# Decoder step: staged sigmoids, the sums of unit 30 and two units' weight sums change their place

## The diff under test

It moves operations between places of the same engine's order, and eight weight sums from VectorE to GpSimd; no arithmetic changes. ScalarE stages each of the first two sigmoids of a `pb` unit behind the copy of a product instead of ahead of it. In unit 30, VectorE does the sum of slot 1 ahead of normalizing row 1, and the gating of row 0 and normalizing of row 2 come after the subtraction of slot 4; the swish of row 0 moves on ScalarE accordingly. GpSimd does the weight sums for units 37 and 41, which VectorE did in units 36 and 40. The load of the first old halves stands earlier in the DMA order of unit 40.

```diff
--- before.py
+++ after.py
@@ -789,6 +789,8 @@
                 if kind == "pa" and i:
                     load_old(i)
 
+                if u == NPB:
+                    load_old(0)
                 if ahead:
                     load_rb21(u + 2)
                 if u == 0:
@@ -839,8 +841,6 @@
                     load_ga(6)
                 if n == 8:
                     spill_ya(6)
-                if u == NPB:
-                    load_old(0)
                 if kind == "pb" and i < 3:
                     load_sgb(3 * i + 3)
 
@@ -930,6 +930,25 @@
                 raw, s0, s1 = w_step(v, n)
                 G.tensor_tensor(wop[:, s0:s1, 1, :], raw, f(wop[:, s0:s1, 0, :]), ALU.subtract).then_inc(wlo, 1)
 
+            def pool_weight_sum(v, n):
+
+                u1, u3 = u13[v % 2][:, 0, :], u13[v % 2][:, 1, :]
+                if n == 0:
+                    pool.wait_ge(rb11_in, 16 * (v + 1))
+                    pool.wait_ge(u13_in[v % 2], u13_at(v))
+                    pool.wait_ge(wlo, w_at(v - 2, 3))
+                    pool.wait_ge(usum, usum_at(v - 1, 3))
+                else:
+                    pool.wait_ge(usum, usum_at(v, n - 1))
+                if n == 1:
+                    pool.wait_ge(rb22_in, 16 * (v + 1))
+                    pool.wait_ge(wlo, w_at(v - 1, 2))
+                if n == 3:
+                    pool.wait_ge(rb21_in, 16 * (v + 1))
+                    pool.wait_ge(wlo, w_at(v - 1, 5))
+                out, x, y = ((u1, rb11, u3), (u2, u1, rb22), (u3, u3, rb22), (u4, u2, rb21))[n]
+                G.tensor_tensor(out, x, y, ALU.add).then_inc(usum, 1)
+
             for n in range(4):
                 w_lo(0, n)
 
@@ -943,16 +962,24 @@
 
             for u in range(1, NU):
                 v = u + 1
+                sums = u in (NZ, NPB)
                 if u > 1:
                     w_lo(u, 5)
+                if sums:
+                    pool_weight_sum(v, 0)
                 if v < NU:
                     w_lo(v, 0)
                 if v < VSUM:
                     u3_sum(v)
+                if sums:
+                    pool_weight_sum(v, 1)
                 if v < NU:
                     w_lo(v, 1)
                 if v < VSUM:
                     u4_sum(v)
+                if sums:
+                    pool_weight_sum(v, 2)
+                    pool_weight_sum(v, 3)
                 if v < NU:
                     w_lo(v, 2)
                 if v + 1 < VSUM:
@@ -1322,6 +1349,8 @@
                 if u == NPB - 1:
                     x_high(2, 0)
                 first_product(u)
+                if kind == "pb":
+                    stage_sigmoids(i, 0)
                 if u == 1:
                     x_high(0, 4)
                     w_hi(1, 5)
@@ -1377,12 +1406,8 @@
                 if more and not w2_last:
                     w_hi(v, 2)
                 act_first(u)
-                if kind == "pb":
-                    stage_sigmoids(i, 1)
                 if n == 1:
                     mean_row(2)
-                if n == 5:
-                    norm_swish(0)
                 if n == 2:
                     square_row(2)
                 if n == 3:
@@ -1399,11 +1424,14 @@
                     x_high(1, 6)
                 if u == NPB:
                     x_high(2, 6)
+                if kind == "pb":
+                    stage_sigmoids(i, 1)
                 if more and w2_last:
                     w_hi(v, 2)
                 if more:
                     w_hi(v, 3)
                 if n == 5:
+                    norm_swish(0)
                     norm_swish(1)
                     norm_swish(2)
                 if n == 6:
@@ -1440,8 +1468,6 @@
                     w_hi(v, 5)
                 if n == 4:
                     std_row(2)
-                if more and UNITS[v][0] == "pb":
-                    stage_sigmoids(UNITS[v][1], 0)
 
             merged_late(0)
             merged_late(1)
@@ -1661,6 +1687,8 @@
                     dve.wait_ge(rb11_in, 16 * (v + 1))
                     dve.wait_ge(u13_in[v % 2], u13_at(v))
                     dve.wait_ge(wlo, w_at(v - 2, 3))
+                    if v > VSUM:
+                        dve.wait_ge(usum, usum_at(v - 1, 3))
                     if v - 2 < VSUM:
                         dve.wait_ge(a2, 16 * (v - 2))
                 else:
@@ -1857,8 +1885,6 @@
                     add_square(3)
                 if n == 4:
                     add_square(6)
-                if n == 5:
-                    normalize_c(1)
                 if u == NZ - 1:
                     x_sum(1, 1)
                     x_low(1, 0)
@@ -1867,13 +1893,13 @@
                     x_low(2, 0)
                 if u == NZ:
                     x_low(1, 4)
-                    weight_sum(u + 1, 0)
                 if u == NPB:
                     x_low(2, 4)
-                    weight_sum(u + 1, 0)
 
 
                 c11(u)
+                if n == 5:
+                    normalize_c(1)
                 if u == 1:
                     x_low(0, 5)
                 if u == NZ:
@@ -1897,9 +1923,6 @@
                     center(6)
                 if n == 4:
                     add_square(7)
-                if n == 5:
-                    gate_c(0)
-                    normalize_c(2)
                 if n == 6:
                     gate_c(2)
                     normalize_c(4)
@@ -1929,13 +1952,13 @@
                 if u == NPB:
                     x_low(2, 6)
                 after_c22(u)
-                if u in (NZ, NPB):
-                    for step in (1, 2, 3):
-                        weight_sum(u + 1, step)
                 if kind == "short":
                     sample_a(i)
                 if spread:
                     conv_a(cb, steps[1], steps[2])
+                if n == 5:
+                    gate_c(0)
+                    normalize_c(2)
                 if n == 8:
                     gate_c(7)
                 if u == NZ - 1:
```

## The program it belongs to

```python
z = rmsnorm(h, norm_g)
proj = jnp.einsum('btd,de->bte', z, w_in)           # 1024 -> 9216 columns
a_val, a_glu, a_gate, b_h, b_c, b_b, b_gate, m_a, m_b = jnp.split(proj, SPLIT_IDX, axis=-1)
u_a = a_val * jax.nn.sigmoid(a_glu)
c_a, new_buf_a = causal_dwconv(buf_a, u_a, conv_a_w)  # width 31
c_a = layernorm(c_a + conv_a_b, ln_a_g, ln_a_b)
y_a = jax.nn.silu(c_a) * jax.nn.silu(a_gate)
u_b = b_c * b_h
c_b, new_buf_b = causal_dwconv(buf_b, u_b, conv_b_w)  # width 3
y_b = b_b * c_b * jax.nn.silu(b_gate)
merged = (jax.nn.sigmoid(m_a) * jnp.einsum('btc,cd->btd', y_a, w_pa)
          + jax.nn.sigmoid(m_b) * jnp.einsum('btc,cd->btd', y_b, w_pb))
h = h + jnp.einsum('btd,de->bte', merged, w_out)      # then a final rmsnorm
```

## Baseline

| | before |
|---|---|
| median of 3 runs | 1066.88 us (1065.69 to 1069.13) |
| the profiled execution | 1073.57 us, span 1071.7 us |
| TensorE matmul (PE) busy | 1029.4 us, 96% of the span |
| VectorE (DVE) busy | 828.3 us, 77% |
| ScalarE (ACT) busy | 472.4 us, 44% |
| GpSimd (POOL) busy | 512.9 us, 48% |
| granted TensorE clock, mean | 0.991 |

### Its profile

The page is one execution under the profiler, slowest core; times in us unless marked ns, Lnnn a source line. Parts: engine busy times, 40 slices in busy tenths (PEclk is TensorE's granted clock), DMA queues, the critical chain, the costliest instruction groups (busy, mean ns, idle before and its releaser), DMA issues. The chain is left out here.

```text
span 1071.7 us, 19851 instructions
## 1 busy us (share of the span) xinstructions
PE 1029.4 (96%) x7948; PEld 1001.4 (93%) x7948; DVE 828.3 (77%) x906; ACT 472.4 (44%) x725; POOL 512.9 (48%) x369
## 2 busy tenths in 40 slices
PE   5898999999999999999999999899998999999997
PEld 5898999999999999999999999899998999998885
DVE  6779989899898989999896575875595398765533
ACT  7752443433444343344334556457463355232311
POOL 3155665656656565565664554345573445420000
PEclk9999999999999999999999999999999999999999
DMA  8675756666665675666557455574945836455321
GB/s 269 162 167 143 180 143 161 171 146 163 168 169 145 153 180 136 173 162 170 139 147 231 147 175 173 184 255 164 307 150 166 278 109 208 146 201 177 118 80 40
DMA packets 183535, 181.03 MB, mean 169 GB/s; under 512 B 9135, under 2 KB 145455, under 8 KB 182404
## 3 DMA queue, kind: packets, MB, share of 16 engines
q1 hardware_dynamic: 168468, 152.50, 44.2%
q0 software_dynamic: 14976, 27.27, 14.2%
HBM read 118.46 MB, written 35.00 MB: 143 GB/s over the span
## 5 line engine op out<-in xcount | busy, mean ns | idle before, releaser
L2040 PE MATMUL pp<-xop,wop 128*128 128x262 f32 (+1 forms) x7224 | 894.6, 286 | 23.2 <-DVE big L1690 7.1
L2040 PEld LDWEIGHTS pp<-xop,wop 128*128 128x128 f32 x7224 | 887.4, 190 | 28.3 <-issue 24.8
L931 POOL TENSOR_TENSOR wop<-ring,wop 128x512 fp32r<-128x512 f32 (+1 forms) x256 | 436.9, 1713 | 397.5 <-ACT wop L998 390.2
L998 ACT ACTIVATE wop<-ring 128x512 fp32r<-128x512 f32 (+1 forms) x262 | 181.6, 700 | 227.4 <-PE pp L2040 217.6
L1588 DVE SCALAR_TENSOR_TENSOR big<-big,cst 128x513 f32<-128x513 f32 x112 | 110.5, 987 | 0.8
L2200 PE MATMUL pp<-xop,wop 128*128 128x512 f32 x384 | 89.2, 394 | 0.0
L2200 PEld LDWEIGHTS pp<-xop,wop 128*128 128x128 f32 x384 | 72.0, 188 | 16.8
L1599 DVE SCALAR_TENSOR_TENSOR spare<-big,tap_sum,spare 128x512 f32<-128x512 f32 x112 | 83.8, 748 | 0.3
L1588 DVE SCALAR_TENSOR_TENSOR spare<-big,cst,spare 128x512 f32<-128x512 f32 x112 | 83.6, 747 | 0.0
L1690 DVE TENSOR_TENSOR big<-big,pp 128x524 f32<-128x524 f32 (+1 forms) x43 | 29.9, 696 | 52.8 <-PE pp L2040 50.6
L1677 DVE TENSOR_TENSOR ring<-ring 128x512 f32<-128x512 f32 x68 | 64.6, 990 | 0.2 <-DMA ring<-in_w_pb_dram 0.2
(11 more groups left out here) (128 smaller groups left out, 715.9 us busy)
## 6 DMA issues: line engine op xcount, KB each, us to landing
ring<-in_w_in_dram SPq DMA_DIRECT2D x222, 256.0 KB, 3.4
ring<-ring POOLq DMA_DIRECT2D x104, 256.0 KB, 4.4
big<-c_spill SPq DMA_DIRECT2D x16, 516.0 KB, 5.2
big<-yb_spill SPq DMA_DIRECT2D x5, 1032.0 KB, 8.4
big<-ya_spill SPq DMA_DIRECT2D x5, 1032.0 KB, 9.4
m_spill<-big SPq DMA_DIRECT2D x16, 262.0 KB, 4.3
yb_spill<-big SPq DMA_DIRECT2D x8, 516.0 KB, 5.3
c_spill<-big SPq DMA_DIRECT2D x8, 516.0 KB, 4.5
```

Source lines behind the costliest of these rows:

```text
L931: G.tensor_tensor(wop[:, s0:s1, 1, :], raw, f(wop[:, s0:s1, 0, :]), ALU.subtract).then_inc(wlo, 1)
L998: A.activation(wop[:, s0:s1, 0, :], raw, ACT.Copy).then_inc(whi, 1)
L2040: last = T.matmul(out, wop[:, s, wp, P * k:P * (k + 1)], xop[s][:, xp, k, n * ch:n * (ch + 1)], start=(s in FRESH and k == 0 and m == 0), ...
```

## Expected

With the matrix engine busy 96%, the change could win no more than the gaps it closes: 4.5 + 2.5 + 2.4 + 2.3 = 11.7 us, less about 1.7 us for new waits, 10 us off 1066.9; 1057 us predicted, range 1053 to 1062.

## Measured

The kernel now needs 0.71% less time.

| | before | after |
|---|---|---|
| median of 4 runs | 1068.01 us (1065.69 to 1069.53) | 1060.12 us (1059.14 to 1060.90) |
| ratio to before | | 0.9929, 95% interval 0.9909 to 0.9949 |
| the profiled execution | 1073.57 us, span 1071.7 us | 1060.90 us, span 1059.1 us |
| TensorE matmul busy | 1029.4 us, 96% | 1023.5 us, 97% |
| VectorE busy | 828.3 us | 827.0 us |

The kernel became 7.9 us faster; 10 us were forecast. The two profiled spans differ by more, 12.6 us, because 4.75 us of it arise before the change acts: the first column-sum matmul of unit 29 starts at 655.87 us before and at 651.12 us after. All kernels run the same code up to there, and their traces scatter from 650.55 to 655.87 us.

What follows compares the result with a forecast made beforehand.

Steps and rivals of the forecast that it cites:

- Unit 30: Gaps of 1.06 us (fourth product's copy) and 3.78 us (slot 4's subtraction) should both go; about 4.5 us back.
- Unit 36: Copy's 1.63 us wait behind a staged sigmoid and the next gap of 0.97 us; about 2.5 us back.
- Unit 37: The 1.62 us gap, ended by a store queued behind a weight load waiting for GpSimd, was expected to stay.
- Unit 38: The 2.36 us gap, first product's copy behind a sigmoid whose load lands late, should go; 2.4 us in the sum.
- Unit 41: The 2.35 us gap, waiting for merges of old halves, should go through their earlier load; 2.3 us in the sum.
- The strongest way to the other side: Units 36 and 40: late low weight parts from GpSimd add some 6 us each, ending about 1069 us; slower 0.04.

## Review

### Why the prediction came out right, and which of its terms missed

The main cause of the gain is two of the four parts. The staged sigmoids alone took 6.5 us off by the ratio of the timed runs (4.6 us in their trace), the new order of unit 30 alone 4.1 us (3.8 us), and both together, without the weight sums on GpSimd and without the earlier load, reached 1059.58 us (ratio 0.9896, 0.9877 to 0.9916), against 1061.25 us (0.9934, 0.9911 to 0.9957) for the whole change beside it. All six runs of the two parts (1056.67 to 1059.70 us) were faster than all eight of the whole change (1059.90 to 1068.38 us). So sums and load add nothing to the two, and together cost something; whether that is 1.7 us, as the medians say, or 4 us, as the ratios say, stays open.

The forecast was a sum of gaps of the matrix engine, 11.7 us to be closed less 1.7 us for new ones, and it held that the change can win no more than the gaps it closes. That premise was wrong. From the column sums of unit 29 to the output projection the gaps shrank by 5.6 us only (16.8 to 11.2 us); the other 2.3 us of the 7.9 came from the same 2384 matmuls running in less time. Most of that is the granted clock, by an estimate from the rows at the end: about 1.6 us are won back behind the closed gap of 3.78 us and 1.5 us behind that of 2.35 us, and 1.6 us are lost behind the new gap in unit 31; where the rest comes from was not traced. So the total came nearer to 10 us than the gaps alone would have brought it, and that part is luck. By stretches of the two traces, the 7.88 us are 3.31 up to slot 2 of unit 36, 1.37 from there to slot 4 of unit 37 (31.03 to 29.66), 2.60 to unit 40 (55.20 to 52.60), and 0.60 in units 40 to 43. Point by point:

- Unit 30, 4.5 us forecast from two gaps (1.06 and 3.78 us) that should go when VectorE adds and subtracts the unit's products before it normalizes its rows: both gaps went, so this mechanism was right. The order alone gave 4.0 us up to unit 36, the whole change 3.3 us in one trace and 5.2 us in another, some 0.5 us of these two from a shorter gap at the start of unit 36. That the order alone came so near 4.5 us is luck: the displaced rows were expected to cost some tenths at slot 5's subtraction, but the price appeared in unit 31, where the engine, now early, met a buffer whose store had not landed, a new gap of 1.81 us, in the other runs 1.39 to 2.35 us. Against it stands what the forecast did not count either: behind the old gap of 3.78 us only 43 matmuls ran in 6.71 us at a granted clock of 0.75, where 57 would fit at 0.118 us each; these 1.6 us (an estimate) are given back. In the first trace of the whole change the new gap, with a clock of 0.53 behind it, took as much away again.
- Unit 36, 2.5 us forecast: from slot 2 to slot 6 the whole change took 1.3 us less in its first trace (14.67 to 13.37) and 2.6 us less in its second (12.09). The staged sigmoid did free the copy (its gap of 1.63 us is gone in every kernel with that part). In the first trace two further waits stood behind the copy: the load of the input's last quarter, for which ScalarE waited 1.33 us, and VectorE's low part, which took 3.21 us in GpSimd's row of operations where it had taken 2.31 us. In the second these were 0.57 and 2.41 us. With the sums back on VectorE the remaining gap was 0.27 us.
- Unit 37, forecast to keep its gap of 1.62 us behind a store: it kept 1.56 us, in the second run of the same kernel 3.16 us.
- Unit 38, 2.4 us forecast: the gap went, with 2.6 us in its stretch.
- Unit 41, 2.3 us forecast, because its merges of old and new halves would start earlier with the earlier load; 0.6 us measured in units 40 to 43, 1.0 us in the second trace. This step failed. The old halves did arrive earlier and the merges did start earlier, but they then ran beside six low weight parts on GpSimd, and merges of 0.70 us took up to 2.89 us, so the engine still waited 1.52 us, and 1.04 us more in unit 42. With the sums back on VectorE and the early load kept, the merges ran into the same six operations, and the gap was 1.96 us. In unit 40 the sums on GpSimd stretched the last low part from 2.30 to 3.34 us and opened a gap of 1.17 us in both traces of the whole change (1.23 us with the sums alone), which no kernel without these sums has.
- The strongest way to the other side was GpSimd delivering the next unit's low weight parts late, with the weight loads and stores behind them, at 6 us in each of two places. Its sums took 1.29 to 3.36 us each, where up to 2.5 us were expected. The delay came in one place of one trace, and smaller: in the second trace of the whole change the store that unit 37 waits for was issued some 1.4 us later against the engine than with the sums on VectorE, and the gap was 3.16 us with a clock of 0.50 behind it. GpSimd also cost time by another road, through VectorE's operations.
- What the forecast overlooked in its sum: moving the weight sums closes gaps that the sigmoids close already. Alone, the sums shortened units 36 to 39 by 3.7 us (90.99 to 87.32) and lost 1.6 us of it in units 40 to 43 (80.44 to 82.06). Beside the two main parts they won nothing: from slot 2 of unit 36 to slot 1 of unit 40 it took 81.4 and 81.8 us without them and 82.3 and 84.0 us with them.

The lock between the two engines is known to the Trainium skill: "SBUF — State Buffer", section "Who interferes with whom", says that a VectorE instruction with two inputs in this memory contends with a GpSimd instruction that reads it, and that the port which they share is an exclusive lock, so that whichever came second is blocked. This case's trace agrees: a weight sum on GpSimd, 1.29 us long elsewhere, that began at 877.62, inside a low part running from 877.02 to 879.82, ended at 880.97, 1.15 us behind it.

What the earlier load is worth was seen only beside the two main parts with the sums on VectorE: there unit 41's gap shrank from 2.35 to 1.96 us and units 40 to 43 from 85.24 to 84.63 us, in one trace each. How much it is worth without any of GpSimd's work beside the merges was not tried and stays open.

### What to carry to other kernels

Where one engine is busy 96% of the time, go through its gaps and ask of each not only what ends it, but what would end it next: a load, a store still under way, or the next operation of the same chain. Parts that close the same gap don't add up; run them apart, and run the whole without each. Work moved from VectorE to GpSimd is not gone from VectorE: here VectorE's operations with two inputs in the on-chip memory and GpSimd's took turns, so give GpSimd work where VectorE's results are not waited for, and look at which of GpSimd's later operations it pushes back.

### What the runs showed of the hardware

A gap can cost more than itself, because the granted clock can be lower behind it. Busy time of the matrix engine in stretches of the trace (from:to, us, PE busy and matmuls, granted clock, share of the DMA engines, GB/s), first after the change:

```profile
690.38:694.00 3.62, 3.62 (x17) 0.53 1.05 335
694.00:700.00 6.00, 6.00 (x51) 1.00 0.75 279
```

and in the second run of the whole change:

```profile
690.60:694.00 3.40, 3.37 (x27) 1.00 1.06 389
...
817.82:821.00 3.18, 3.18 (x15) 0.50 1.05 399
```

Behind the gap of 1.81 us the clock was near its lower level of 1.2 GHz (0.53) and 17 matmuls ran in 3.62 us, where at 2.4 GHz (1.00) 51 ran in 6.00 us, or 31 in 3.62: 14 matmuls of 0.118 us, 1.6 us lost besides the gap. Behind the same place's gap of 1.39 us in the other run the clock stayed at 1.00. Behind 3.16 us it fell to 0.50. In the kernel before, 0.75 was granted behind the gap of 3.78 us in unit 30, and 0.65 behind the gap of 2.35 us in unit 41:

```profile
683.29:690.00 6.71, 6.71 (x43) 0.75 0.39 96
...
845.22:848.00 2.78, 2.78 (x23) 1.00 0.55 174
...
914.58:918.00 3.42, 3.42 (x19) 0.65 0.56 164
918.00:930.00 12.00, 12.00 (x98) 0.96 0.55 197
```

The gap's length alone does not decide: behind the gap of 2.36 us in unit 38 (845.22) the clock stayed at 1.00. So closing such a gap can give back more than its length, and a new one can take more.
